# Sparse attention: transposing the exponentials by a product with a scaled diagonal instead of scaling the rows first

### What is the reference?

```python
    qg = q.reshape(bq, tq, H_DSA_KV, H_DSA // H_DSA_KV, HEAD_DIM)
    logits = jnp.einsum('bqgrd,bqkgd->bqgrk', qg, kg).astype(jnp.float32) * HEAD_DIM ** -0.5
    logits = jnp.where(valid[:, :, None, None, :], logits, -jnp.inf)
    p = jax.nn.softmax(logits, axis=-1)
    o = jnp.einsum('bqgrk,bqkgd->bqgrd', p.astype(v.dtype), vg)
```

### Which lines change?

Each transpose of a block of exponentials by the identity becomes a matmul of the block with `dg`, a diagonal matrix of the inverse sums. GpSimd makes `dg` for each job and group by scaling the identity (128 x 128), and no longer touches the rows. Four buffers `dg` are added, and a wait before one is written again.

```diff
@@ -1112,6 +1112,7 @@
         mx = [carve(8).rearrange("p (g k) -> p g k", g=2) for _ in range(2)]
         nm = [carve(2) for _ in range(2)]
         rs, ri = ([carve(2) for _ in range(4)] for _ in range(2))
+        dg = [carve(2 * P).rearrange("p (g q) -> p g q", g=2) for _ in range(4)]
         DJOBS = [(t, c) for t in range(NT) for c in range(3)]
         NDJ = len(DJOBS)
         DUNITS = [(e, k) for e, (t, c) in enumerate(DJOBS) for k in range(t // 4 + 1)]
@@ -1175,7 +1176,8 @@
                         pe.wait_ge(s_dc, at(s_dc, U0 + i))
                         for g in range(2):
                             for b in range(w // P):
-                                k = nc.tensor.transpose(bank[4 + g][:, b * P:(b + 1) * P], lg[f % 4][:, g, x * FREE + b * P:x * FREE + (b + 1) * P], ident[:])
+                                k = nc.tensor.matmul(bank[4 + g][:, b * P:(b + 1) * P], lg[f % 4][:, g, x * FREE + b * P:x * FREE + (b + 1) * P],
+                                                     dg[f % 4][:, g, :], start=True, stop=True)
                         k.then_inc(s_dt, 1)
                     if 0 < x <= len(js):
                         t = DJOBS[f][0]
@@ -1215,10 +1217,11 @@
         def sparse_gpsimd(pool, l):
             J0 = l * NDJ
             for e in range(NDJ):
-                w = (DJOBS[e][0] + 1) * P
                 pool.wait_ge(s_dr, at(s_dr, J0 + e + 1))
+                if e >= 4:
+                    pool.wait_ge(s_dt, at(s_dt, l * NDU + DFIRST[e - 3]))
                 for g in range(2):
-                    nc.gpsimd.tensor_scalar(lg[e % 4][:, g, 0:w], lg[e % 4][:, g, 0:w], ri[e % 4][:, g:g + 1], None, ALU.mult).then_inc(s_dn, 1)
+                    nc.gpsimd.tensor_scalar(dg[e % 4][:, g, :], ident[:], ri[e % 4][:, g:g + 1], None, ALU.mult).then_inc(s_dn, 1)
 
         def sparse_vector(dve, l):
             U0, J0 = l * NDU, l * NDJ
```

### What does the profiler show before the change?

How to read it: one execution, slowest core, us unless ns; L and a number is a source line. 1 busy time by engine, 2 the same in 40 slices (tenths; PEclk the granted TensorE clock), 3 DMA queues, 4 the chain that set the end, 5 groups by cost and what they waited for, 6 DMA issues and landing times. The chain is left out here.

```text
span 6484.4 us, 75282 instructions
## 1 busy us (share of the span) xinstructions
PE 5560.4 (86%) x25296; PEld 3108.6 (48%) x25296; DVE 3764.3 (58%) x6079; ACT 1750.8 (27%) x2999; POOL 1824.0 (28%) x1441
## 2 busy tenths in 40 slices
PE   7987999997667986998989779999976579869989
PEld 4431446544434555664454315465444345556644
DVE  2551999955997541222425419999469975412224
ACT  2542101103324651220035411010033246512200
POOL 3210035003555871000032000450035558800000
PEclk9985999998878996888989859999988789967789
DMA  1001201111001004443210012011110010044532
GB/s 56 20 9 23 81 19 52 59 47 68 33 4 43 31 6 140 145 160 104 94 60 16 12 23 78 20 55 58 47 66 32 6 41 31 6 153 131 160 104 94
DMA packets 332449, 386.58 MB, mean 60 GB/s; under 512 B 102577, under 2 KB 254130, under 8 KB 328402
## 3 DMA queue, kind: packets, MB, share of 16 engines
q1 hardware_dynamic: 313682, 378.20, 18.5%
q10 hardware_dynamic: 18432, 4.20, 0.3%
HBM read 292.43 MB, written 89.93 MB: 59 GB/s over the span
## 5 line engine op out<-in xcount | busy, mean ns | idle before, releaser
L863 DVE TENSOR_SCALAR_CACHE_REDUCE arena<-arena 128x384 uint8<-128x384 f32 (+14 forms) x960 | 1404.6, 1533 | 6.9 <-DVE arena L892 0.5
L761 PE MATMUL banks<-arena 128*128 128x512 f32 x2176 | 936.7, 592 | 0.0
L1089 DVE TENSOR_TENSOR_SCAN arena<-arena 128x129 f32<-128x129 f32 (+3 forms) x480 | 711.1, 1535 | 300.5 <-POOL arena L1032 281.8
L764 PE MATMUL banks<-arena 128*128 128x384 f32 (+3 forms) x2336 | 724.4, 466 | 32.4 <-DMA arena<-in_w_in 32.4
L761 PEld LDWEIGHTS banks<-arena 128*128 128x128 f32 x2176 | 410.3, 189 | 522.0 <-issue 522.0
L1039 POOL TENSOR_TENSOR arena<-arena 128x256 f32<-128x256 f32 (+3 forms) x240 | 520.2, 2168 | 391.9 <-DVE arena L1089 359.5
L1221 POOL TENSOR_SCALAR arena<-arena 128x128 f32<-128x128 f32 (+15 forms) x192 | 577.6, 3020 | 184.6 <-DVE arena L1247 184.6
L764 PEld LDWEIGHTS banks<-arena 128*128 128x128 f32 (+1 forms) x2336 | 420.4, 184 | 300.1 <-issue 64.1
L1597 PE MATMUL banks<-arena 128*128 128x512 f32 (+1 forms) x1088 | 472.1, 596 | 50.9 <-DMA arena<-in_w_out 50.9
L1236 DVE CUSTOM_DVE_ANT_0 arena<-banks,arena 128x512 f32<-128x512 f32 (+3 forms) x480 | 274.1, 608 | 366.3 <-PE banks L1168 347.3
L320 PE MATMUL banks<-arena 64*128 64x512 f32 (+3 forms) x1216 | 422.1, 603 | 23.8 <-ACT arena L366 18.3
(11 more groups left out here) (182 smaller groups left out, 6954.0 us busy)
## 6 DMA issues: line engine op xcount, KB each, us to landing
arena<-in_cache_sb_kv SPq DMA_DIRECT2D x256, 384.0 KB
arena<-in_cache_dsa_kv SPq DMA_DIRECT2D x256, 128.0 KB
arena<-in_x_prompt SPq DMA_DIRECT2D x32, 512.0 KB, 4.4
arena<-mixT SPq DMA_DIRECT2D x32, 512.0 KB, 4.1
arena<-xs SPq DMA_DIRECT2D x32, 512.0 KB, 4.4
arena<-in_w_in SPq DMA_DIRECT2D x8, 1536.0 KB, 7.2
out<-arena SPq DMA_DIRECT2D x64, 192.0 KB, 1.9
mixT<-arena SPq DMA_DIRECT2D x40, 256.0 KB, 2.2
```

The lines of the kernel that those rows point to most:

```text
L761: m = nc.tensor.matmul(bank[i % 4][:, :], W2[c % 2][:, k, j * P:(j + 1) * P], xT[:, k, t * FREE:(t + 1) * FREE], start=(k == 0), stop=(k = ...
L764: m = nc.tensor.matmul(bank[i % 4][0:rows_of(t), 0:WD[name]], xT[:, k, t * P:t * P + rows_of(t)], W2[c % 2][:, k, 0:WD[name]], start=(k == ...
L863: nc.vector.tensor_scalar(out[0:r, 0:v.shape[-1]], v, thr[0:r, t:t + 1], 0.0, ALU.is_ge, ALU.add, accum_out=cnt[0:r, t:t + 1]).then_inc(s_ ...
L1089: nc.vector.tensor_tensor_scan(stay[n % 3][:, h, a:FREE + 1][:, ::-1], k, k, first, ALU.mult, ALU.min).then_inc(s_bs1, 1)
```

### How long did it take before?

| | before |
|---|---|
| median of 3 runs | 6468.6 us |
| profiled execution | 6486.12 us, span 6484.4 us |
| TensorE busy | 5560.4 us (86%) |
| VectorE busy | 3764.3 us (58%) |
| ScalarE busy | 1750.8 us (27%) |
| GpSimd busy | 1824.0 us (28%) |
| scaling of the rows by GpSimd (L1221) | 577.6 us, 192 operations, mean 3020 ns |

### What happened to the run time?

Slower: a run takes 2.6% more time than it did.

| | before | after |
|---|---|---|
| median | 6473.79 us (4 runs, 6464.78 to 6494.64) | 6644.6 us (4 runs, 6641.99 to 6647.03) |
| ratio after / before | | 1.0259 (95% interval 1.0233 to 1.0285) |
| span of the profiled execution | 6484.4 us | 6641.5 us |
| TensorE busy | 5560.4 us | 5742.3 us |
| GpSimd busy | 1824.0 us | 1359.1 us |

It grew by 158.6 us, and the whole span by 157.1 us, so the loss lies in the stage that was changed. The medians differ by 170.8 us; the interval of the ratio, 151 to 184 us on the 6473.79 us of before, holds the 158.6.

A forecast was written before the change was run, and what follows sets the result against it. The prediction took TensorE to bound the sparse stage. An extra pass of 177 us, less 45 us hidden in waits and 7 us of GpSimd waits, gave 125 us on 6468.6 us: 6594 us, range 6550 to 6635 us.

The forecast's parts named there:

- TensorE bounds the stage, GpSimd does not: Sparse stage: TensorE busy 38.15 of 40 us, GpSimd 34.77; TensorE's own waits for GpSimd at the transposes only 6.7 us.
- The product does not run at the rate of the value products: Changed transposes: the float32 product fills all 128 columns, while value products write separate 64-column halves that can run side by side.
- The rival in which the diagonal product ran the same way: Changed transposes: two passes at 0.064 us each cost no more than the transpose, about 6455 us; chance of faster 0.04.
- The price of the product: Changed transposes: one more full-width pass of 0.108 us for each of 1632 blocks, 177 us, all on TensorE.
- The hidden part: Transposes and value products: 45 us of the extra passes fit into TensorE's waits, and 6.7 us of GpSimd waits go.
- GpSimd's 7 us: Transposes, both layers: TensorE's own waits for GpSimd, 6.7 us, taken away at most by shrinking GpSimd's work.
- The wait of 1.24 us in a late job: TensorE's wait for a copy behind two long exponentials; eight more passes, 0.87 us, fit into it.
- all 74.2 us at the two lines: TensorE's waits at transposes and value products, 57.5 + 16.7 us, mostly for a copy; 45 us taken as hiding extra passes.
- The sum: Whole kernel: 177 - 45 - 7 = 125 us slower, 6468.6 + 125 = 6594 us; chance of slower 0.91.

### Why the direction was right and the size too small

**The main cause.** A 128 x 128 transpose in float32 is one matmul instruction, one pass through TensorE; a float32 product of the same block is two (3264 for 1632 blocks). And TensorE already set the pace of this stage, busy 38.15 of 40 us. The changed line grew from 234.4 to 430.6 us of TensorE time and the two sparse stages from 745.6 to 904.2 us. With only the transpose written as a product and GpSimd left as it was, the stages took 903.0 us and the kernel 6630.11 us. With the transposes put back and only GpSimd's work made smaller, the kernel took 6471.13 us against 6476.12 us, no measurable difference.

**TensorE bounds the stage, GpSimd does not: right.** This was read from TensorE's 38.15 of 40 us busy, and from its own waits for GpSimd, 6.7 us. Cutting GpSimd's operations at this line from 577.6 to 113.3 us left TensorE at 38.14 of 40 us. The stages were 4.4 us shorter, but TensorE's busy time in them fell by as much (4.6 us) and its waits for GpSimd did not (8.1 us).

**The product does not run at the rate of the value products: right.** Those also appear as two instructions each and take as long in sum as the transposes (226.1 and 234.4 us), but they fill only 64 columns, and by their rate two of them go on side by side. The rival in which the diagonal product ran the same way would have given about 6455 us. The diagonal product measured 0.120 us more a block than a transpose. The Trainium skill, "TensorEngine Tiling (Array Packing)", section "Gotcha 2: Feature Incompatibilities", says that column tiling and the float32 transpose mode exclude each other. No run here shows that exclusion; what the trace shows is the rates, 0.064 us for a narrow pass (sixteen in 1.02 us) and 0.124 us for a full-width pass of the product (sixteen in 1.99 us). The Trainium skill, "TensorE: Matmul & The Clock Gate", section "Terms", says that transpose mode is 4 times faster for float32. Here the ratio of busy times is 430.6 / 234.4 = 1.84, and the measurement decides.

**The price of the product, taken as one extra pass of 0.108 us, 177 us in all: this step missed.** 0.108 us was a quarter of a 512-column pass, and repeated transposes confirm it for a plain pass: the second costs 0.110 us, the third 0.108 us. But a product is not two transposes. It took 0.120 us more than one transpose, 196.2 us for 1632 blocks, 19 us more than forecast; against two transposes it is 17.9 us dearer in busy time and 16.7 us at the stages. The weight loads of the product take 193 ns each on average, those of the transposes 142 ns; a group of sixteen loads lasts 1.86 us in one and 1.73 us in the other. That fits the difference, but nothing that ran separates the load from the pass, so the cause of these 17 to 18 us stays open.

**The hidden part, forecast as 45 + 7 = 52 us: this step missed too.** It counted on TensorE's waits for ScalarE's copy (45 us, put down mostly to copies behind two long exponentials) and on its waits for GpSimd (7 us). Of the 196.2 us, 196.2 - 158.6 = 38 us did not show. Idle time makes 31.1 us of that: at the changed line it fell from 57.5 to 26.4 us. GpSimd's 7 us can't be told apart in it: with the product and the rows still scaled by GpSimd the idle time is 26.5 us, the same.

The wait of 1.24 us in a late job, behind two long exponentials, did vanish, as forecast. From 2150 us to the last logits of the first layer, TensorE's waits for the copy at the changed line fell from 17.9 to 3.2 us. What did not vanish are waits for a copy that itself waits for the transposes: when these take longer, the copy starts later by as much. In the last jobs, after the logits are done, they were 5.2 and 6.6 us in the two layers and are 5.5 and 5.5 us. At the value products, whose waits lie in the short first jobs, the idle time was 16.7 us and is 16.7 us. One such wait in the last jobs, with the copy in front of it. Before:

```profile
2452.28 1.01 ACT L1207 COPY arena<-banks 128x1024 f32<-128x1024 f32 x1 [2.21 <-PE banks L1178]
2453.43 1.06 PE L1178 MATMUL banks<-ident,arena 128*128 128x128 f32 x8 [1.19 <-ACT arena L1207]
```

After:

```profile
2514.68 1.01 ACT L1209 COPY arena<-banks 128x1024 f32<-128x1024 f32 x1 [3.17 <-PE banks L1179]
2515.84 2.02 PE L1179 MATMUL banks<-arena 128*128 128x128 f32 x16 [1.19 <-ACT arena L1209]
```

The forecast took a share of all 74.2 us at the two lines, when only waits whose end is fixed by other work can be filled. With each transpose issued twice, idle time at the line fell by 30.8 us, and with three only by 3.3 us more.

The other 6.5 us of the 38 are no hidden wait, and the forecast had no term for them. The busy time of the two other TensorE lines of the stage is shorter (value products 226.1 to 222.8 us, logits 249.9 to 246.8 us), with the same instructions. That fits the granted clock (the third figure from the end of the lines below), which is 0.50 from 2090 to 2100 us in both kernels and rises in the next 20 us, earlier in the kernel after. From 2087 to 2200 us, before and after:

```profile
2087.00:2200.00 113.00, 98.76 (x772) 59.32 (x772) 59.94 (x267) 68.25 (x135) 82.77 (x49) 0.89 0.14 47
```

```profile
2087.00:2200.00 113.00, 99.58 (x776) 69.05 (x776) 50.41 (x227) 56.89 (x121) 25.95 (x44) 0.92 0.14 46
```

Over the stages it was 0.97 and 0.96 before and 0.98 and 0.98 after. That the change did this is not shown: with only GpSimd's work made smaller it was 0.96 and 0.98. Without this luck the forecast of the hidden part would have been about 21 us too high instead of 14.

**The sum.** 125 us was forecast; the stages grew by 158.6 us. The two misses point the same way, 19 + 14 = 33 us, and that is the whole of the gap at the stages. The medians differ by 170.8 us, 12 us more, and 6644.6 us lies above the range's upper end of 6635 us. Those 12 us match the scatter of the kernel before: its profiled execution, from which the stages are read, was 12.3 us over its median, and where in it they lie is not shown. The last 5 us are the median of before, 6468.6 us with three runs and 6473.79 us with four.

### What carries over to other kernels?

Folding a scaling into a transpose is not free in float32: in this kernel the transpose is one pass through TensorE and the product two and a bit, 0.120 us more for each 128 x 128 block. Move work from GpSimd to TensorE only in a stage that TensorE does not already pace. And when pricing what a busy engine's idle time can absorb, count only the waits that end at a time set by other work; a wait at the end of a chain that runs through the lengthened instruction moves along with it.

### What did the runs show of the hardware?

- The idle time of the weight loads that was put down to GpSimd went up, from 58.4 to 75.2 us, when GpSimd's busy time in the stage fell to a seventh (34.77 to 4.72 us in one stretch of 40). The matmuls' own waits for GpSimd, 6.7 us, were small but did not go away either: 8.1 us.
- A float32 product of 128 x 128 with 128 columns costs 0.011 us more than two transposes of the same block; its weight loads show 193 ns each against 142 ns. Why it is dearer is not shown.
- The granted clock did not suffer from the longer work: 1.00 in the stretch from 2240 to 2280 us with transposes and with products, 0.97 and 0.96 over the two stages before and 0.98 in both after.
- The stretch behind the second sparse stage has the same code in all kernels, 2752 matmul instructions in each trace. It took from 764.8 us at a mean granted clock of 0.84 (transposes issued twice) to 796.6 us at 0.80 (the kernel after). Medians of whole executions carry this scatter, so differences of 10 to 20 us are read at the stages.
